# Attention in head pairs: values stationary in two column halves, probabilities streamed, key sums on GpSimd

### Which function is being tuned?

```python
def mla_attend(qn, qr, kn, kr, v):
    s = jnp.einsum('bqhd,bkhd->bhqk', qn, kn) + jnp.einsum('bqhr,bkr->bhqk', qr, kr)
    prob = jax.nn.softmax(s.astype(jnp.float32) * MLA_SCALE, axis=-1).astype(v.dtype)
    return jnp.einsum('bhqk,bkhd->bqhd', prob, v)

def dn_output(o, z, gain):
    zf = z.astype(jnp.float32).reshape(B, L, DN_HEADS, DN_DV)
    return (rmsnorm(o, gain) * jax.nn.silu(zf)).reshape(B, L, DN_HEADS * DN_DV)

def token_mixer(h, hc, cos, sin, p, with_ctx):
...
    mla_lat = mla_latent_attention(qn, qr, jnp.concatenate([kn, kn_c], axis=1),
                                   jnp.concatenate([kr, kr_c], axis=1), jnp.concatenate([v, v_c], axis=1))
...
    dn_lat = dn_output(o_l, z, p["dn_norm"]).astype(h.dtype)
    y_lat = jnp.concatenate([mla_lat, dn_lat], axis=-1) @ p["w_out"]
```

### What was edited?

Heads are worked in four pairs. In every step of a pair (one query half, one key tile) both heads' scores are made, then both products with the values: a head's 128x64 value tile is stationary, and its 128x512 probabilities are streamed, so a step has two float32 matmuls with 64 output partitions each, to partitions 0 to 63 for the first head and 64 to 127 for the second, accumulated in one PSUM bank over ten steps, two steps behind the scores. The ones column is gone: GpSimd adds up the probability tiles over the keys, and two matmuls with a 128x64 block of ones (`den`) turn each total into the denominator on 64 partitions; VectorE takes the reciprocal and writes the result straight to `mixT`, feature major, so the `at` transposes are gone. `PT` is a ring of five steps, which ScalarE refills after PE and GpSimd have read. Keys of two heads come from one 128-column matmul. Row maxima of the first two heads are made before the scores; those of the next pair are spread over the steps. The delta rule's output gating takes one fused VectorE operation per head and tile and moves into the first pair's steps. The other buffers are moved to make room.

```diff
-        atto = take(LT, H * VD)
-        assert arena.top == qk_at
...
-        ka = take(2, TOK)
-        V = take(TT * H, VD + 1)
+        ka = take(4, TOK)
+        V = take(TT * H, VD)
         qb = take(SEQ).bitcast(BF16)
         kb = take(TOK).bitcast(BF16)
-        PT = take(2, TT, 512)
-        mx, rden = take(2, LT), take(LT, 4)
+        PT = take(PT_STEPS, 2, 512)
+        qa_high = take(2, SEQ)
+        mx = take(4, LT)
         ssd, rd = take(LT, DH), take(LT, DH)
         gates_at = persistent_top - 9 * 2 * TT * DH
         rot = arena.tensor[:, gates_at:gates_at + 512]
-        assert arena.top <= dn_top - 4096 - 1536, arena.top
+        squares_at = dn_top - LT * DH * DK - 5 * DH * P
+        assert arena.top <= squares_at, arena.top
+        arena.top = squares_at
+        psum_keys = take(2, 2, 512)
+        rden = take(512)
...
-        att = [("ku", 0), ("qu", 0)] + [("v", k) for k in range(TT)] + [("ku", 1), ("qu", 1)] + [("mx", 0, j) for j in range(LT)] + [("nm", 0, 0)]
-        max_bank = lambda item: 3 * (item[2] % 2) if item[1] == 0 else 0
-        spread = {5 + 2 * j: j for j in range(LT)}
-        for h in range(H):
-            for n in range(2 * TT):
-                att.append(("sc", h, n // TT, n % TT))
-                if h + 1 < H:
-                    if n == 0 and h > 0:
-                        att.append(("ku", h + 1))
-                        att.append(("qu", h + 1))
-                    if n in spread:
-                        att.append(("mx", h + 1, spread[n]))
-                    if n == 15:
-                        att.append(("nm", h + 1, 0))
-                if n == 1 and h > 0:
-                    att.append(("pv", h - 1, 1))
-                if n == 2:
-                    att.append(("nm", h, 1))
-                if n == (12 if h else 19):
-                    att.append(("pv", h, 0))
-                if h == 1 and n % 2 == 1 and n < 2 * LT:
-                    att.append(("dt", n // 2))
-        att.append(("pv", H - 1, 1))
+        def att_heads(p):
+
+            return (2 * p, 2 * p + 1)
+
+        def att_step(p, i, k):
+
+            return (p * 2 + i) * TT + k
+
+        def att_projections(p):
+
+            return [("ku", p, n) for n in range(3)] + [("qu", h, i) for h in att_heads(p) for i in range(2)]
+
+        first, second = att_projections(0), att_projections(1)
+        att = first + [("v", k) for k in range(2)]
+        for j in range(LT):
+            att += [("v", j + 2), ("mx", 0, j)]
+        for j in range(LT):
+            att += second[j:j + 1] + [("mx", 1, j)]
+        att += [("nm", 0, 0), ("nm", 1, 0)]
+        beside = {}
+        for p in range(PAIRS):
+            put = lambda n, item: beside.setdefault(2 * TT * p + n, []).append(item)
+            a, b = att_heads(p)
+            put(1, ("nm", a, 1))
+            put(2, ("nm", b, 1))
+            if p == 0:
+                for t in range(LT):
+                    put(8 + t, ("dt", t))
+            if p + 1 < PAIRS:
+                if p > 0:
+                    for n, item in enumerate(att_projections(p + 1)):
+                        put(n // 2, item)
+                for j in range(LT):
+                    put(5 + j, ("mx", a + 2, j))
+                    put(12 + j, ("mx", b + 2, j))
+                put(14, ("nm", a + 2, 0))
+                put(19, ("nm", b + 2, 0))
+        n_steps = PAIRS * 2 * TT
+        for n in range(n_steps + PV_LAG + 2):
+            if n < n_steps:
+                p, i, k = n // (2 * TT), n // TT % 2, n % TT
+                att += [("sc", h, i, k) for h in att_heads(p)]
+                att += beside.get(n, [])
+            m = n - PV_LAG
+            if 0 <= m < n_steps:
+                att.append(("pv", m // (2 * TT), m // TT % 2, m % TT))
+            m = n - PV_LAG - 2
+            if m >= 0 and m % TT == TT - 1:
+                att.append(("den", m // (2 * TT), m // TT % 2))
...
+        sc_bank = lambda item: 3 + item[1] % 2
+        mx_bank = lambda item: 3 * (item[2] % 2) if item[1] < 2 else 0
+        pv_bank = lambda p, i: 5 + 2 * i
         for item in att:
             if item[0] == "mx":
-                plan(item, max_bank(item))
+                plan(item, mx_bank(item))
             elif item[0] == "sc":
-                plan(item, 3 + (item[2] * TT + item[3]) % 3)
+                plan(item, sc_bank(item))
+            elif item[0] == "pv":
+                if item[3] == 0:
+                    plan(item[0:3], pv_bank(item[1], item[2]))
             else:
-                for i in range({"ku": 3, "qu": 2}.get(item[0], 1)):
-                    plan(item + (i,), 6 + misc % 2, parts=2 if item[0] == "qu" else 1)
-                    misc += 1
-        for t in range(LT):
-            plan(("at", t), 6 + t % 2)
+                alternate = ("sc", 0, 0, 0) not in banks.jobs
+                plan(item, 6 + (misc % 2 if alternate else 0), parts=2 if item[0] == "qu" else 1)
+                misc += 1
...
-                    for i, (c0, cn) in enumerate(CHUNKS):
-                        b = banks.acquire(pe, item + (i,))
-                        banks.filled(pe.matmul(ps[0:NOPE, b, 0:cn], w_k[:, h * NOPE:(h + 1) * NOPE], kvnT[:, c0:c0 + cn],
-                                               start=True, stop=True), item + (i,))
+                    p, (c0, cn) = item[1], CHUNKS[item[2]]
+                    b = banks.acquire(pe, item)
...
                 elif kind == "pv":
-                    i = item[2]
-                    for k in range(TT - 3, TT):
+                    p, i, k = item[1:]
+                    if k == 0:
+                        b = banks.acquire(pe, item[0:3])
+                        if p == 0 and i == 0:
+                            banks.await_read(pe, ("v", TT - 1))
+                            banks.await_read(pe, ("v", TT - 2))
+                    b = pv_bank(p, i)
+                    for h in att_heads(p):
                         banks.await_read(pe, ("sc", h, i, k))
-                    if h == 0 and i == 0:
-                        banks.await_read(pe, ("v", TT - 1, 0))
-                        banks.await_read(pe, ("v", TT - 2, 0))
-                    b = banks.acquire(pe, item + (0,))
-                    for j in range(4):
-                        for k in range(TT):
-                            ins = pe.matmul(ps[:, b, j * (VD + 1):(j + 1) * (VD + 1)], PT[:, i, k, j * P:(j + 1) * P], V[:, k * H + h, :],
-                                            start=(k == 0), stop=(k == TT - 1))
-                    banks.filled(ins, item + (0,))
+                    for n, h in enumerate(att_heads(p)):
+                        ins = pe.matmul(ps[64 * n:64 * n + 64, b, :], V[:, k * H + h, :], PT[:, att_step(p, i, k) % PT_STEPS, n, :],
+                                        start=(k == 0), stop=(k == TT - 1))
+                    if k < TT - 1:
+                        ins.then_inc(pv_read, 1)
+                    else:
+                        banks.filled(ins, item[0:3])
+                elif kind == "den":
+                    p, i = item[1:]
+                    pe.wait_ge(keys_summed, 2 * (TT - 1) * (2 * p + i + 1))
+                    b = banks.acquire(pe, item)
+                    for n in range(2):
+                        ins = pe.matmul(ps[64 * n:64 * n + 64, b, :], ones[:, 0:VD], psum_keys[:, i, n, :], start=True, stop=True)
+                    banks.filled(ins, item)
                 elif kind == "dt":
-                    pe.wait_ge(dn_out, LT)
-                    b = banks.acquire(pe, item + (0,))
+                    pe.wait_ge(dn_out, h + 1)
+                    b = banks.acquire(pe, item)
                     for j in range(DH):
                         ins = pe.transpose(ps[:, b, j * P:(j + 1) * P], oacc[:, h, j * P:(j + 1) * P], ident)
-                    banks.filled(ins, item + (0,))
-            for i in range(2):
-                banks.await_read(pe, ("pv", H - 1, i, 0))
-            for t in range(LT):
-                b = banks.acquire(pe, ("at", t))
-                for j in range(4):
-                    ins = pe.transpose(ps[:, b, j * P:(j + 1) * P], atto[:, t, j * P:(j + 1) * P], ident)
-                banks.filled(ins, ("at", t))
+                    banks.filled(ins, item)
...
+                    n = att_step(h // 2, item[2], item[3])
+                    if n >= PT_STEPS and h % 2 == 0:
+                        old = n - PT_STEPS
+                        if old % TT < TT - 1:
+                            act.wait_ge(pv_read, (TT - 1) * (old // TT) + old % TT + 1)
+                        else:
+                            banks.await_full(act, ("pv", old // (2 * TT), old // TT % 2))
+                        act.wait_ge(keys_summed, 2 * ((TT - 1) * (old // TT) + max(old % TT, 1)))
                     b = banks.await_full(act, item)
-                    banks.release(act.activation(PT[:, item[2], item[3], :], ps[:, b, :], ACT.Exp, scale=SCALE), item)
```

(137 more changed lines are left out.)

83 lines of the change are left out of this document (41 added, 42 removed).

### Where does the old version spend its time?

How to read it: one execution, slowest core, us unless ns; L and a number is a source line. 1 busy time by engine, 2 the same in 40 slices (tenths; PEclk the granted TensorE clock), 3 DMA queues, 4 the chain that set the end, 5 groups by cost and what they waited for, 6 DMA issues and landing times. The chain is left out here.

```text
span 2312.5 us, 25589 instructions
## 1 busy us (share of the span) xinstructions
PE 2140.7 (93%) x9364; PEld 1314.3 (57%) x9364; DVE 810.7 (35%) x1287; ACT 639.1 (28%) x1271; POOL 427.9 (19%) x361
## 2 busy tenths in 40 slices
PE   7999999989899999899999999769999999999991
PEld 3554444688888888375665765434444444444440
DVE  1840678533444444633333125521111111111115
ACT  2411333244344343433333322211111111111113
POOL 0430010456645563200000000000000000000002
PEclk9989999999999999899999989879999999999995
DMA  9520101321000000001000041337888888888866
GB/s 358 221 64 2 36 23 59 111 73 37 20 19 20 20 19 29 1 1 37 1 1 1 1 188 64 134 121 272 355 320 332 345 321 350 326 322 356 319 246 236
DMA packets 75764, 332.85 MB, mean 144 GB/s; under 512 B 6992, under 2 KB 36000, under 8 KB 62624
## 3 DMA queue, kind: packets, MB, share of 16 engines
q1 hardware_dynamic: 63728, 288.14, 32.4%
q0 software_dynamic: 7200, 26.22, 3.2%
q10 hardware_dynamic: 4752, 17.30, 1.8%
HBM read 297.49 MB, written 34.16 MB: 143 GB/s over the span
## 5 line engine op out<-in xcount | busy, mean ns | idle before, releaser
L815 PE MATMUL ps<-arena 128*128 128x128 f32 x3568 | 429.8, 280 | 48.3 <-DVE arena L1615 15.8
L815 PEld LDWEIGHTS ps<-arena 128*128 128x128 f32 x3568 | 409.7, 185 | 68.5 <-issue 29.1
L1055 PE MATMUL ps<-arena 128*128 (+1 forms) x528 | 234.9, 596 | 3.0 <-ACT arena L1267 3.0
L1073 PE MATMUL ps<-arena 128*128 x528 | 232.3, 592 | 1.3 <-ACT arena L1281 1.3
L1061 PE MATMUL ps<-arena 128*128 (+1 forms) x528 | 232.4, 591 | 0.0
L1161 ACT ACTIVATE arena<-ps 128x512 f32<-128x512 f32 x260 | 152.7, 600 | 234.1 <-PE ps L815 234.1
L877 PE MATMUL ps<-arena 128*128 128x512 f32 (+1 forms) x512 | 194.2, 538 | 0.0
L1875 DVE TENSOR_TENSOR arena<-arena,ps 128x512 f32<-128x512 f32 x33 | 22.7, 688 | 448.0 <-PE ps L1061 448.0
L1445 POOL COPY arena<-arena 128x1 int32 (+1 forms) x34 | 6.2, 181 | 905.9 <-PE ps L1045 638.4
L1061 PEld LDWEIGHTS ps<-arena 128*128 128x128 f32 x528 | 99.7, 189 | 127.3 <-issue 127.3
L1055 PEld LDWEIGHTS ps<-arena 128*128 128x128 f32 x528 | 98.6, 192 | 116.3 <-issue 114.3
(11 more groups left out here) (284 smaller groups left out, 2077.5 us busy)
## 6 DMA issues: line engine op xcount, KB each, us to landing
arena<-in_w_exp_gate SPq DMA_DIRECT2D x33, 2048.0 KB, 12.2
arena<-in_w_exp_up SPq DMA_DIRECT2D x33, 2048.0 KB, 16.4
arena<-in_w_exp_down SPq DMA_DIRECT2D x33, 2048.0 KB, 8.8
yb_dram<-arena ACTq DMA_DIRECT2D x33, 512.0 KB, 11.1
arena<-in_w_ada SPq DMA_DIRECT2D x4, 4096.0 KB, 17.9
arena<-gate_rows SPq DMA_DIRECT2D x20, 512.0 KB, 3.7
arena<-in_w_ada SPq DMA_DIRECT2D x4, 2048.0 KB, 16.2
arena<-in_x SPq DMA_DIRECT2D x16, 512.0 KB, 3.8
```

The costliest lines, as they stand in the source:

```text
L815: ins = pe.transpose(out, lhsT(h), ident) if transpose else pe.matmul(out, lhsT(h), rhs(h), start=True, stop=True)
L1055: ins = pe.matmul(ps[:, 2, :], xT[:, k, :], weights(n, 0, k), start=(k == 0), stop=(k == KT - 1))
L1073: ins = pe.matmul(ps[:, 5 + half, :], hidT[:, j, :], weights(n + 1, DOWN_AT, 2 * j + half), start=(j == 0), stop=(j == FT - 1))
```

### How fast was the old version?

| | |
|---|---|
| time, median of 3 runs | 2307.8 us (2307.08 to 2314.47) |
| span of the profiled execution | 2312.5 us |
| PE busy, share of the span | 2140.7 us (93%) |
| DVE, ACT, POOL busy | 810.7, 639.1, 427.9 us |
| mean granted TensorE clock in the profiled execution | 0.962 |

### Faster or slower?

New time over old: 0.991, so faster.

The changed kernel takes 2289.9 us (median of 4 runs, 2282.8 to 2294.9) against 2307.9 us before: a ratio of 0.991, 95% interval 0.989 to 0.993, so 18 us faster. The profiled execution of the changed kernel has a span of 2293.1 us. The first lines are of its page, as in the table of before.

The account below looks back on a forecast made before the run. TensorE was taken to bound attention: 166 us removed, less 113 us of added value and denominator matmuls, less 8 us of stalls, saves 45 us, giving 2262 us, range 2222 to 2306.

Parts of the forecast that it names:

- What is taken away: TensorE in attention: removed value products, transposes and key projections count in full, together 166 us.
- Whether the halves overlap: Value and denominator matmuls on TensorE: the two heads' column halves overlap partly, three slots for four, 113 us, likeliest case.
- The rival with the halves wholly at once: Value and denominator matmuls on TensorE: both column halves fully concurrent, 76 us, giving 2226 us; chance 0.35.
- Stalls of 8 us: TensorE in attention: 8 us charged for projections sharing a PSUM bank, early maxima and the last denominator's waits.
- GpSimd off the path: GpSimd's 144 additions: 1.9 to 2.5 us a step against at least 2.6 us of TensorE, so not limiting.
- The strongest counter-case: Attention: halves one after another (151 us), GpSimd's additions hold up the probability ring, stalls reach 25 us: 2318 us.

### Why was the prediction wrong?

The prediction was 2262 us, range 2222 to 2306, a saving of 45 us. Measured: 2289.9, a saving of 18. The time is inside the range and on the side forecast, but the saving is only 0.4 of the forecast one.

**The main cause of the measured outcome.** Attention was made faster because the value products cost TensorE 1.01 us a step as two half-array matmuls at once, 81 us in 80 steps, where they had cost about 150 us. With the value matmuls put back on the whole array, one after another, and all else left alone (the two heads' products then fall into one sum), the kernel took 2328.3 us against 2289.9. The gain of the halves is thus 38.5 us, and without it the change is slower than the kernel before by 0.8%. Of the missing 27 us most went into the order of the new items: with the same work and three places of the order mended (the projections take two PSUM banks in turn, GpSimd's first cast of a pair comes a step earlier, value matmuls stand between two maxima items) the kernel took 2266.9 us, 23 us less.

**What is taken away: right in the main.** It was argued that TensorE never waits more than a microsecond, so that what is taken from it counts in full: 166 us of value matmuls, transposes and key projections. These went. But 5.8 us of the 166 were no work: they are what the last value product took longer (14.87 us against 9.04), at a granted clock of 0.59. And already before, TensorE waited 3.2 us for VectorE ahead of the first score (at 946.5 us), the part of attention that the change made longer. What is taken from TensorE counts in full only where its next work is ready, and after the change it often was not.

**Whether the halves overlap: wrong in the mechanism, nearly right in size by luck.** It was argued that a head's second record must wait for its own half, so only three slots of four would be used, 113 us for values and denominators. The trace shows both halves at once: four records in 1.01 us. But each turn between whole-array scores and half-array values costs: a last-pair step was 2.92 us, and its columns need 2.58 (1.72 for two scores and 0.86 for two halves at once). With the values on the whole array the step was 3.44 us, just the sum of its columns. So 0.34 us a step is for the turns, 27 us in all, and values with turns cost 80 x 1.20, 96 us, plus 8.3 us for the eight denominators: 104 us against the 113. Two errors cancelled, the missing overlap and the missing turns. The rival with the halves wholly at once had the overlap right, and its 76 us left out the turns, 28 us too little. Doing half of the turns by grouping two steps' values gave 2291.8 us, no gain: the scores then waited for their one bank, and the maxima for VectorE and GpSimd. So no order has been shown that saves the turns.

**Stalls of 8 us: the step that failed.** The prediction charged 8 us for stalls: projections sharing one PSUM bank, the first two heads' maxima ahead of any scores, and the last denominator waiting for GpSimd and a reciprocal. By the same sum, 166 less 104 less the measured saving of 18 leaves 44 us of stalls and lowered clock. The traces show them directly. In attention TensorE was idle 43.7 us where it had been 12.4, 31 us more. Its busy time fell by 45 us where 62 us of work had gone, which leaves 17 us: the 5.8 us above, which were no work, and, as an estimate, 11 us by which the matmuls of the changed kernel were slower, at a mean granted clock of 0.94 against 0.96. (That is 48 us; some 5 us less outside attention, without a known cause, bring it near the 44.) The places it named did stall, but were priced too low; left out were two more, the maxima items one behind the other and the casts behind GpSimd's additions, and the clock. The runs show of the 44 us:

- 23 us: the order at the pair boundaries. Projections of the next pair shared one PSUM bank and waited for ScalarE and VectorE; two maxima items stood one behind the other on one set of banks; GpSimd's cast came late behind its additions, so the first maxima waited 1.7 us in each pair. From 1055 to 1255 us the mended order had TensorE busy 194 us in place of 179, and at a granted clock of 1.00 in place of 0.97 and 0.95.
- 5 to 8 us, near the noise: the reciprocal. It had been a 128x4 operation of 0.18 us sixteen times; feature major it has 128x512 elements and takes 3.36 us eight times, once at the very end. With a copy in its place the kernel took 2284.6 us, and its ratio's interval overlaps a little with that of the changed kernel; the last wait of attention fell from 6.4 to 3.8 us.
- The rest, about 14 us, was not isolated. The traces place some 4 us in the stretch up to the first score (54.5 us against 38.3, of which about 12 are moved work), where TensorE waited 11.0 us in place of 7.0, mostly for VectorE's maxima and rotations.

**GpSimd off the path: right in the main.** An addition took 1.27 us on average, inside the estimate of 1.04 to 1.39. With the additions all but left out (8 columns of 512 were added) the kernel took 2281.3 us, 8.5 less, an uncertain size since the intervals overlap, and the step of the last pair stayed 2.92 us. The price that the traces show is the delay of the casts queued behind the additions (waits of 5.2 us, 0.7 without them); the granted clock was also higher without it, 1.00 against 0.97 and 0.95 from 1055 to 1255 us. The mended order takes away the same waits, so the two gains don't add up.

**The strongest counter-case** (halves one after another, and GpSimd's additions holding up the probabilities so that stalls reach 25 us, 2318 us) was wrong in both parts: the halves overlap, and the stalls were even larger but came from elsewhere, since without the additions the step did not get shorter. The run on the whole array, which has its first part, took 2328.3 us.

### What carries over to other kernels?

Two matmuls with 64 output columns can run at once in different column halves, but count some 0.3 us, as measured here, for each turn from whole-array matmuls to halves and back. When the work of the engine that sets the pace is cut by tens of microseconds, charge the stalls place by place from the new order: list each PSUM bank's reader beside its next writer, and each engine on which a small urgent operation stands behind long ones. A change of layout changes the shape of every small operation behind it: 128x4 had become 128x512.

### What was not expected of the hardware?

- Turning from 97x128 score matmuls to 128x64 ones and back costs 0.34 us a step (2.92 us against 2.58), and none of it is seen when all are on the whole array (3.44 us for four of 0.86).
- The float32 matmul's two records don't keep the halves from overlapping: two heads' four records took 1.01 us, and twelve in a row at the last steps 2.63 us, 0.88 us for four.
- The granted clock fell after a wait of 1.7 us in one place (value records in 1.92 us in place of 1.08 after the wait at 1126 us) and not in another (the same wait, ending at 1226.9 us, was followed by 1.08 us). What decides it is open.
- VectorE's reciprocal of 128x512 from PSUM takes 3.36 us, where a copy of the same shape takes 0.69 us.
